# Two-layer mixture-of-experts encoder: expert rows gathered in quarters and turned on VectorE, last down weights in chunks, merges shared out

## The edit

Rows are gathered in quarters: for each strip of 32 slots one indirect transfer puts, on 32 partitions for each quarter of a row, a quarter of the row (256 numbers, 1 KB). VectorE's transpose of 32x32 blocks then gives the transposed unit without TensorE and PSUM. The index arithmetic works on 40 strips where it had 10 units. The down weights of the last unit come in four chunks, each with its own semaphore, and the product runs chunk by chunk over both halves. For token tiles 2 and 3 ScalarE scales the gathered rows by their gates, GpSimd adds the pair, and VectorE adds the sum; merges and normalizations alternate.

```diff
-                done(v.scalar_tensor_tensor(by_choice(past), view(iota[:], 0, [[0, 2 * NT], [1, NU]]), -float(P),
+                done(v.scalar_tensor_tensor(by_choice(past), view(iota[:], 0, [[0, 2 * NT], [1, NS]]), -float(STRIP),
...
-                v.tensor_copy(row_at[:], ps[:, 7, 0:NU]).then_inc(slots_done, 1)
+                v.tensor_scalar(row_at[:], ps[:, 7, 0:NS], iota[:, quarter_at:quarter_at + 1], None, ALU.add
+                                ).then_inc(slots_done, 1)
...
                 def gather_rows(u):
-                    pool.indirect_dma_start(xg[u % 2], None, token_rows,
-                                            bass.IndirectOffsetOnAxis(ap=row_at[:, u:u + 1], axis=0)
-                                            ).then_inc(xg_in[u % 2], 16)
+                    for a in range(P // STRIP):
+                        at = u * (P // STRIP) + a
+                        pool.indirect_dma_start(xg[u % 2][:, a * QUARTER:(a + 1) * QUARTER], None, token_quarters,
+                                                bass.IndirectOffsetOnAxis(ap=row_at[:, at:at + 1], axis=0)
+                                                ).then_inc(xg_in[u % 2], 16)
...
-                    pool.wait_ge(xgT_ps[L], 2 * u)
+                    pool.wait_ge(xgT_done[L], 2 * (u - 1))
                     gather_rows(u)
...
                     up(u)
-                    turn_rows(u + 1)
                     if u > 0:
                         down(u - 1)
...
+                def turn_rows(u):                      # VectorE, in place of TensorE's turn and copy_rows
+                    dve.wait_ge(xg_in[u % 2], 16 * 4 * (L * (NU // 2 - 1 + u % 2) + (u + 1) // 2))
+                    dve.wait_ge(up_mm[L], u)
+                    for half in range(2):
+                        v.transpose(xgT[:, half * 4:half * 4 + 4, :],
+                                    view(xg[u % 2], half * 4, [[1, ND // 2], [QUARTER, P // STRIP], [ND, STRIP]])
+                                    ).then_inc(xgT_done[L], 1)
...
+                        for c in range(NF):
+                            for piece, p in pieces:
+                                if (piece, p) in IN_CHUNKS:
+                                    sp.dma_start(weights(L, HOME[piece, p][0], piece)[:, c, :],
+                                                 expert(wdl, L, expert_at[p])[:, c, :]).then_inc(last_down_in[c], 16)
...
+                def last_down():
+                    pe.wait_ge(hidT_done[L], LAST + 1)
+                    pe.wait_ge(y_copied[L], LAST * 2)
+                    for c in range(NF):
+                        pe.wait_ge(last_down_in[c], before_chunks[c] + 16 * len(IN_CHUNKS) * (L + 1))
+                        for half in range(2):
+                            for a, n, p in strips(LAST):
+                                last = pe.matmul(ps[a:a + n, 2 + half, :], hidT[:, c, a:a + n],
+                                                 home(DOWN, p)[:, c, half * 512:(half + 1) * 512],
+                                                 start=(c == 0), stop=(c == NF - 1))
+                            if c == NF - 1:
+                                last.then_inc(down_mm[L], 1)
...
+            def gate_rows(L, t):                       # ScalarE, tiles 2 and 3
+                act.wait_ge(gathered[t], (L + 1) * 32)
+                for k in range(2):
+                    row = Yg[L][t // 2][:, 2 * (t % 2) + k, :]
+                    nc.scalar.activation(row, row, ACT.Copy, scale=gts[:, t, k:k + 1]).then_inc(rows_gated, 1)
...
+                for t in (2, 3):                       # GpSimd, behind the gathers by token
+                    pool.wait_ge(rows_gated, HR + 2 * (2 * L + t - 1))
+                    rows = Yg[L][t // 2]
+                    pool.tensor_tensor(rows[:, 2 * (t % 2), :], rows[:, 2 * (t % 2), :], rows[:, 2 * (t % 2) + 1, :],
+                                       ALU.add).then_inc(rows_paired, 1)
...
                 def merge(t):
+                    if t >= 2:
+                        dve.wait_ge(rows_paired, HR + 2 * L + t - 1)
+                        v.tensor_tensor(h[:, t, :], Yg[L][t // 2][:, 2 * (t % 2), :], h[:, t, :], ALU.add
+                                        ).then_inc(merged, 1)
+                        return
...
+                merge(0)
                 if L == 0:
-                    merge(0)
-                    merge(1)
-                    norm(0)
-                    merge(2)
-                    merge(3)
-                else:
-                    for t in range(NT):
-                        merge(t)
-                    norm(0)
-                for t in range(1, NT):
-                    norm(t)
+                    norm(0)
+                    merge(1)
+                else:
+                    merge(1)
+                    norm(0)
+                for t in range(2, NT):
+                    merge(t)
+                    norm(t - 1)
+                norm(NT - 1)
```

More of the change, by code:

```diff
@@ L37 @@
 NU = sum(STRIPS) * STRIP // P
+NS = NU * P // STRIP
+QUARTER = D // (P // STRIP)
 CAP, SMALL = 3 * STRIP, 2 * STRIP
@@ L71 @@
 IN_HALVES = (GATE, 0)
+IN_CHUNKS = [(DOWN, p) for p in range(NE) if first_unit(p) == LAST]
 def homes():
@@ L82, in homes @@
         _, b, by, u = free.pop(0)
-        loads[b] += 2 if (by, u) == IN_HALVES else 1
+        if (kind, p) not in IN_CHUNKS:
+            loads[b] += 2 if (by, u) == IN_HALVES else 1
         home[kind, p] = (b, loads[b])
@@ L121, in constants @@
                                     [STRIP * FIRST_STRIP[p] for p in BY_RANK]])[None, :], (P, 1)),
-            np.arange(T).reshape(NT, P).T], axis=1).astype(f),
+            D // QUARTER * np.arange(T).reshape(NT, P).T, j[:, None] // STRIP], axis=1).astype(f),
         "c_fold": (j[:, None] % STRIP == np.arange(NE)[None, :]).astype(f),
@@ L147, in encoder_kernel @@
         rot = sb("rot", [P, NT, 2, DKR // 2])
-        iota = sb("iota", [P, P + EPG * EPG + 2 * NE + NT])
-        row_at = sb("row_at", [P, NU], U32)
+        iota = sb("iota", [P, P + EPG * EPG + 2 * NE + NT + 1])
+        row_at = sb("row_at", [P, NS], U32)
         sm = sb("sm", [P, 512])
@@ L254, in encoder_kernel @@
         first_rows = scratch[:, 3072:4096]
-        in_unit, past, token_of, lane = (scratch[:, 2048 + 80 * n:2128 + 80 * n] for n in range(4))
+        in_strip, past, token_of = (scratch[:, 2048 + 2 * NT * NS * n:2048 + 2 * NT * NS * (n + 1)] for n in range(3))
+        lane = scratch[:, 2048 + 6 * NT * NS:2048 + 6 * NT * NS + 2 * NT]
         yo = [scratch[:, 2048 + 1024 * n:3072 + 1024 * n] for n in range(2)]
@@ L265, in encoder_kernel @@
         token_rows = nc.dram_tensor("token_rows", [T, D], F32, kind="Internal").ap()
+        token_quarters = token_rows.rearrange("t (r n) -> (t r) n", n=QUARTER)
         rows = "(c p) n -> p c n"
@@ L295, in sems @@
             return [sem(f"{name}_{i}") for i in range(n)]
-        sq_in, prm_in, tab_in, gatew_in = (sem(n) for n in ("sq_in", "prm_in", "tab_in", "gatew_in"))
+        sq_in, prm_in, gatew_in, xs_zeroed = (sem(f"{n}_or_chunk_of_last_down_weights_in") for n in (
+            "sq_in", "prm_in", "gatew_in", "xs_zeroed"))
+        tab_in = sem("tab_in")
+        last_down_in = [sq_in, prm_in, gatew_in, xs_zeroed]
+        before_chunks = [16, 16 * 11, 16 * 3, 16 * 4]
         wout_in, lnp_in = sem("wout_in"), sem("lnp_in")
         win_first = wv_in = sems("first_or_v_weights_in", 2)
-        zero_set, xs_zeroed = sem("zero_set"), sem("xs_zeroed")
+        zero_set = sem("zero_set")
         ring_in, masks_in = sems("ring_in", 2), sem("masks_in")
@@ L322, in encoder_kernel @@
         lru_done, ret_var, ret_std, ret_done, retT_ps, retT_done = (sem(n) for n in (
-            "lru_done", "ret_var", "ret_std", "ret_done", "retT_in_psum", "retT_done"))
+            "lru_done", "ret_var_or_rows_gated", "ret_std_or_rows_paired", "ret_done", "retT_in_psum", "retT_done"))
+        rows_gated, rows_paired = ret_var, ret_std
         op_ps, op_used, op_added = sem("outproj"), sem("outproj_used"), sem("outproj_added")
@@ L465, in moe_loads @@
                         for piece, p in pieces:
-                            load(L, piece, expert_at[p], HOME[piece, p][0])
+                            if (piece, p) not in IN_CHUNKS:
+                                load(L, piece, expert_at[p], HOME[piece, p][0])
+                        for c in range(NF):
[3 more added lines that the diff above has]
+                                                 expert(wdl, L, expert_at[p])[:, c, :]).then_inc(last_down_in[c], 16)
                 sp.wait_ge(table_done, 2 * L + 2)
@@ L744, in turn @@
                         last.then_inc(xgT_ps[L], 1)
-                def turn_rows(u):
-                    pe.wait_ge(xg_in[u % 2], 16 * (L * (NU // 2 - 1 + u % 2) + (u + 1) // 2))
-                    turn(xg[u % 2])
                 def turned_extra_rows(j):
@@ L764, in rows_of_slots @@
                     for k in range(2 * NT):
```

(50 more changed lines are left out.)

## The program it belongs to

```python
def _moe(h, router_w, w_gate, w_up, w_down):
    probs = softmax(x @ router_w)               # 16 experts in 4 groups of 4
    # each token: one group, in it the top 2 experts, gates = their normalized probabilities
    def expert_block(xblk, e):
        hid = silu(xblk @ w_gate[e]) * (xblk @ w_up[e])      # 1024 -> 512
        return hid @ w_down[e]                               # 512 -> 1024
    y[token] += gate * expert_block(...)        # for both experts of the token
h = layer_norm(ALPHA * h + mixer(h)); h = layer_norm(ALPHA * h + _moe(h))
```

## Where the time went without the edit

| What | Value |
|---|---|
| median of the runs | 1251.62 us |
| span of the profiled execution | 1246.1 us |
| TensorE busy | 1201.1 us (96%) |
| VectorE / ScalarE / GpSimd busy | 548.5 / 213.7 / 173.2 us |
| indirect transfers' queue, whole span | 4896 packets, 17.83 MB, 3.6% of 16 engines |
| down products (L825, first form), idle before them | 5.5 us, of it 2.3 us for down weights |
| expert stage of layer 0 / layer 1 | about 260 to 494 / 990 to 1224 us |
| transfer engines from 980 to 1216 us | 410 GB/s mean |

### One profiled run, no edit

One profiled execution on the slowest core, in us unless ns is written; L12 is line 12 of the kernel. 1 busy time (PEld: TensorE's weight loads), 2 busy tenths in 40 slices (PEclk: granted clock), 3 DMA queues, 4 the chain that ended last, 5 costly groups with the idle time before them and its releaser, 6 DMA issues.

```text
span 1246.1 us, 14131 instructions
## 1 busy us (share of the span) xinstructions
PE 1201.1 (96%) x5555; PEld 575.6 (46%) x5555; DVE 548.5 (44%) x1066; ACT 213.7 (17%) x336; POOL 173.2 (14%) x132
## 2 busy tenths in 40 slices
PE   8999999899999998899999999999899899999987
PEld 4784474443333333444555555555454433333332
DVE  1885881763111112700655575557625723111107
ACT  0018300210000001112122212221112100000002
POOL 0002100003000002000222232223300022000013
PEclk9999999999999999999999999999999899999998
DMA  9900096399999999343222012200055899999994
GB/s 343 362 1 0 30 393 248 141 346 402 425 428 427 426 427 391 131 117 135 68 68 68 15 54 68 67 0 1 0 218 221 325 400 414 427 427 427 428 423 170
DMA packets 78547, 294.74 MB, mean 237 GB/s; under 512 B 6580, under 2 KB 46360, under 8 KB 65688
## 3 DMA queue, kind: packets, MB, share of 16 engines
q1 hardware_dynamic: 67904, 266.22, 54.3%
q0 software_dynamic: 4896, 17.83, 3.6%
q10 hardware_dynamic: 5688, 9.85, 2.1%
HBM read 271.34 MB, written 22.54 MB: 236 GB/s over the span
## 4 chain that ended last, share of the span: by engine, by line
PE 84%; DVE 7%; DMA 6%; issue 1%; ACT 0%; SPq 0%; DVEq 0%
PE ps L788 20%; PE ps L969 15%; PE ps L825 9%; PE ps L694 8%; PE ps L577 4%; PE ps L991 4%; PE ps L574 4%; PE ps L956 4%; DMA W<-moe_w_down 3%; DMA S<-moe_w_down 3%; PE ps L1021 2%; PE ps L562 2%; PE ps L742 2%; PE ps L845 1%; PE ps L665 1%; DVE S L2042 1%
## 5 line engine op out<-in xcount | busy, mean ns | idle before, releaser
L788 PE MATMUL ps<-W,S 128*64 128x512 f32 (+1 forms) x1200 | 272.7, 593 | 2.0 <-DMA W<-moe_w_up 0.9
L969 PE MATMUL ps<-hT,W 128*128 128x512 f32 x512 | 232.5, 593 | 0.7 <-ACT W L1099 0.7
L788 PEld LDWEIGHTS ps<-W,S 128*64 128x64 f32 (+1 forms) x1200 | 81.6, 123 | 132.6 <-issue 130.7
L788 PE MATMUL ps<-S 128*32 128x512 f32 (+1 forms) x592 | 140.4, 593 | 0.0
L969 PEld LDWEIGHTS ps<-hT,W 128*128 128x128 f32 x512 | 92.8, 191 | 90.4 <-issue 88.5
L825 PE MATMUL ps<-W,hT 128*64 128x512 f32 (+1 forms) x512 | 114.6, 600 | 5.5 <-DMA W<-moe_w_down 2.3
L2180 POOL TENSOR_TENSOR W<-S,sq 128x256 f32<-128x256 f32 x64 | 73.5, 1148 | 159.3 <-PE ps L991 115.5
L1099 ACT ACTIVATE hT<-ps 128x512 f32<-128x512 f32 x68 | 39.1, 597 | 319.1 <-PE ps L825 235.4
L2138 POOL DMA_INDIRECT S<-token_rows,row_at x18 | 17.4, 968 | 505.3 <-PE ps L742 287.1
L825 PE MATMUL ps<-S,hT 128*32 128x512 f32 (+1 forms) x384 | 84.9, 594 | 1.0 <-DVE hT L1983 1.0
L2084 DVE TENSOR_TENSOR S<-S 128x512 f32<-128x512 f32 x64 | 47.8, 747 | 68.2 <-PE ps L991 56.3
(11 more groups left out here) (309 smaller groups left out, 1401.0 us busy)
## 6 DMA issues: line engine op xcount, KB each, us to landing
W<-moe_w_gate SPq DMA_DIRECT2D x22, 2048.0 KB, 17.1
W<-moe_w_up SPq DMA_DIRECT2D x20, 2048.0 KB, 17.1
W<-moe_w_down SPq DMA_DIRECT2D x20, 2048.0 KB, 22.0
S<-moe_w_down SPq DMA_DIRECT2D x12, 2048.0 KB, 22.3
S<-moe_w_up SPq DMA_DIRECT2D x10, 2048.0 KB, 18.9
S<-moe_w_gate SPq DMA_DIRECT2D x8, 2048.0 KB, 17.5
W<-w_in_odd SPq DMA_DIRECT2D x32, 512.0 KB, 6.5
slot_rows<-hT ACTq DMA_DIRECT2D x18, 512.0 KB, 10.7
```

The lines of the kernel that those rows point to most:

```text
L788: last = pe.matmul(ps[a:a + n, bank, :], xgT[:, c, a:a + n], home(kind, p)[:, c, :], start=(c == 0), stop=(c == ND - 1))
L969: last = pe.matmul(ps[:, f % 2, :], ring[slot][:, f, c, :], hT[:, c, :], start=(c == 0), stop=(c == ND - 1))
```

## Measured

Slower: a run takes 0.87% more time than it did.

The changed kernel takes 1262.32 us (median of four runs, 1260.57 to 1263.22) against 1251.45 us before: the ratio is 1.0087, 95% interval 1.0069 to 1.0106. It is 10.9 us slower; 1245 us and a gain had been forecast. The profiled executions stand at 1259.8 us and, before, at 1246.1 us; the latter is the shortest of the four runs before.

What follows compares the result with a forecast made beforehand. In the expert stages the weight stream and TensorE were taken to finish almost together, the stream without slack. Gains of about 4 us in layer 0 and 2.5 us in layer 1 gave 1245 us, range 1235 to 1254 us.

Steps and rivals of the forecast that it cites:

- 1 KB pieces cost transfer time: Row gathers: four with 1 KB packets for each one of 4 KB, costing 3 to 6 us of all sixteen engines per layer.
- time taken from TensorE is not worth much: Expert stages: eight row turns per layer leave TensorE, 10 to 15 us, mostly not worth time because the queues are busy.
- chunks gain 5 to 6.5 us per layer: Last down product: about 1.8 us remains after the last chunk instead of 7.10 and 8.49, gaining 5 to 6.5 us per layer.
- the ends of the stages: Tails: layer 0 gains about 1 us (second tile spared three merges); layer 1 loses about 2 us (merges 2, 3 behind normalizations).
- longer index arithmetic: Ahead of the first unit: the index arithmetic takes about 1 us longer.
- the 1 to 4 us of the sum: Weight stream: the last landing comes 1 to 4 us later per layer, after added costs and 2 us from earlier buffer releases.
- The strongest way to the slower side: Gathers: 1 KB packets cost 0.08 us, weight stream ends some 9 us later per layer, about 1258 us; chance of slower 0.16.

## Review

### Why the prediction was wrong

The kernel became 10.9 us slower for two reasons, each seen by taking it out. The larger is the first gather of each expert stage, that of unit 1 (a unit is 128 token slots): with unit 1 alone gathered whole and turned by TensorE the kernel took 1255.72 us, 7.3 us less by the ratios (1.0029 for 1.0087). The other is the new end of the stage, merges by turns and shared out over three engines: put back, it gave 1258.32 us, 4.9 us less, but only 2.4 us less where the first gather was mended already. With both out the ratio was 1.0010, so the rest of the change, which was to bring the gain, brought none.

- **Missed altogether: the first gather.** The prediction priced the four small gathers that replace a whole one as transfer time and looked at no deadline. Four transfers cost GpSimd four issues, the fourth starting 4 us after the first, and VectorE's turn came on top, so unit 1 began 20.5 us into the stage instead of 17.6, and its products took 15.29 us instead of 13.87 while the mean granted clock was 0.84 over 10 us. All later units have a unit's time in hand. The first has only the time of unit 0, since its row numbers are known no earlier. With the products the releases of buffers came late, and the weight stream did not make up for it: the up weights of unit 7 landed 165.5 us into layer 0's stage, and 162.6 us with the first gather mended. Whether the issues or VectorE's turn weigh more was not tried.
- **Wrong in size: 1 KB pieces cost transfer time** (3 to 6 us per layer were forecast). The gathers' queue took 9.2% of 16 engines over 250 us where it took 9.1%. The estimate took each piece for a packet of 1 KB. The traces record the rows in as many packets of 4096 bytes as before (4352 over the whole run); only the packets of 4 bytes grew in number, so that the count of layer 0 rose from 2448 to 2880.
- **Half right: time taken from TensorE is not worth much.** The turns did go: nine per layer, not the eight of the forecast, 20.8 us of busy time in all, of which 11.0 us came back as longer gate and up products. But TensorE did not come to the last down product early. It gave its lead back at the up weights of unit 7, waiting 4.8 us and then running 64 products in 9.25 us instead of 7.07, and began the last product 228.6 us into layer 0's stage, where it had begun it 226.4 us into it. With all rows turned by TensorE these weights landed at the same point of the stage within 1.2 us as with the first gather mended, and the kernel took 1254.15 us.
- **Failed: chunks gain 5 to 6.5 us per layer.** But for the packets' cost, the forecast let the last chunk land when the whole load had landed, and it took the 33 to 35 us from issue to landing at the end of the chain for a wait that TensorE could come early to. In two kernels that differ in the chunks alone (both causes taken out) the last chunk landed 4.8 and 3.3 us later in the two stages than the whole load, which takes back most of what a shorter product behind the last landing can save (7.10 us less 1.96); and without chunks TensorE reached the product 0.3 us after the load had landed in layer 0, so that there was no wait to save. The two took 1252.7 and 1252.32 us. Where TensorE turned all rows and waited for the last chunk, that chunk landed 6.5 us later in the stage than the whole load before the change.
- **Wrong in layer 0, mis-sized in layer 1: the ends of the stages.** A gain of 1 us and a loss of 2 us were forecast; the trace shows losses of 1.2 and 3.9 us. In layer 0 the merge of tile 1, which now stands behind a normalization, had cost nothing before: it was done at 493.73 us, and VectorE then waited until 496.46 us for TensorE. So the turns alone, on VectorE, gave 20.7 us as before, and the sharing out cost 1.2: beside GpSimd's new additions the first half of that merge took 3.31 us for 1.21, and a step of the normalization 1.67 for 1.19. In layer 1, merges 2 and 3 behind normalizations were seen, but not that GpSimd's additions then run at the same time: the merge of tile 3 took 2.35 us, tile 2's 1.13. Merges by turns on VectorE alone were no better, 1266.85 us, with 3.46 us for an operation that otherwise takes 1.28.
- **Right:** longer index arithmetic, about 1 us forecast; the index product came 0.7 us and the first gather's issue 0.8 us later within the stage. It stood among the costs but did not enter the 1 to 4 us of the sum.

The strongest way to the slower side had been put at 1258 us by costlier packets. The kernel did become slower, but not by them.

Open: what the new ends cost by themselves. With all rows gathered whole and turned by TensorE they were as long as with the whole change in the trace (21.9 and 17.5 us), and the kernel took 1254.15 us, a ratio of 1.0006. With the old ends put back, and unit 1 gathered whole, the end of layer 1 still took 17.1 us where it had taken 14.0. Single traces differ by up to 3 us in stages of the same code, so the times of the kernels carry the argument more than the parts of one trace. The profiled execution after ends 13.7 us later than the one before, 2.8 more than the medians; 1.6 us of it lie ahead of the first expert stage and 2.7 us behind the start of the last normalization, and their cause is not known. Why chunked weights landed later was not tried; their last issues kept SyncE up to 5.18 us each, and the last went out 7.6 us later in the stage than the whole load (201.5 us for 194.0).

### What to carry to other kernels

In a stage whose weight stream hardly pauses (410 GB/s mean in layer 1 before), ask of a faster engine at which load it will next stop: what it saved before that point is given back there, and only what is saved behind the last such stop shortens the stage. When transfers are split, price the issues in a row and the landing of the first unit against its deadline, not only the bytes; and when a last load is cut into chunks, ask when the last chunk lands, which was 4.8 and 3.3 us later than the whole load here. Before work is moved to an idle engine at the end of a stage, lay its times beside those of the engine whose operations it slows (3.46 us for 1.28 here), and keep it off the side of the order that the last product waits for.

### What the runs showed of the hardware

With the merges by turns on VectorE alone, a VectorE operation on 1024 columns with two operands in SBUF that met a GpSimd addition took 3.46 us instead of 1.28; it ended 1.1 us after the 2.34 us addition did, about as if it had waited the addition out. The Trainium skill, "Trainium Architecture — The Big Picture", section "What this means for kernel authors", says that VectorE and GpSimd share a pair of ports by an exclusive lock, not by a split of the bandwidth; the trace agrees, with 2.18 us lost. Not every operation loses: before the change, a VectorE operation of the normalization with one operand in PSUM ran inside a 2.35 us GpSimd addition (from 1232.48 us) at 1.26 us, its length elsewhere.

A gather in 1 KB pieces by 128 partitions took 48 packets a transfer where a whole-row gather took 144 (2448 packets for 17 whole gathers, 2880 for 8 whole and 36 small ones), and its time on the transfer engines was that of whole rows, 9.2% and 9.1%. The trace records the pieces in packets of 4096 bytes, 165 ns each before and 166 ns after on average, and 16 packets of 4 bytes with every gather, about 9 ns each. An issue of an indirect transfer kept GpSimd for 0.95 us and the next came 1.25 us after it.

After a stop of 3.1 to 5.2 us at the up weights of unit 7 TensorE ran its next 64 products in 8.4 to 10.0 us instead of 7.07 us, in the changed kernel and in the five experiments that kept VectorE's turns. Where the stop was 0.2 to 0.3 us, with all rows turned by TensorE, they took 7.07 us. The stretch right behind the stop in the changed kernel (425 to 430 us) had a granted clock of 0.50, the lower level, 1.2 GHz. The stop so cost 1.3 to 3 us more than its own length.
